# A hybrid decoder layer on eight cores: first chunks by k pairs, a mixer in plain fp32, paired loads, a new hand-over between the blocks

## The chip, the cores and the metric

One Trainium2 chip, all 8 NeuronCores, one program on each. The metric is the device time in microseconds (us) of the slowest core. Each core owns 128 of the 1024 tokens, and computes besides them the 128 tokens before its own (the halo), since the attention window reaches back that far; no core talks to another.

## The reference

```python
D_MODEL, SEQ, D_FF, WINDOW, HEAD_DIM = 1024, 1024, 2816, 128, 64
def swiglu(h, w_gate_up, w_down):
    g, u = jnp.split(h @ w_gate_up, 2, axis=-1)
    return (jax.nn.silu(g) * u) @ w_down

cond = jax.nn.silu(c)
mod = (cond @ w_ada[l] + b_ada[l])[:, None, :]
sh1, sc1, g1, sh2, sc2, g2, sh3, sc3, g3 = jnp.split(mod, N_MOD, axis=-1)
h = x * (1 + sc1) + sh1
x = layer_norm(DN_ALPHA * x + 0.5 * (1 + g1) * swiglu(h, ffn1_w_gate_up[l], ffn1_w_down[l]), ln1_g[l], ln1_b[l])
h = x * (1 + sc2) + sh2
q, k, v, u, b_gate, c_gate = jnp.split(h @ w_in[l], split_at, axis=-1)
attn_out = sliding_window_sink_attention(rope(q), rope(k), v, attn_sinks[l])
conv_out = short_gated_conv(u, b_gate, c_gate, conv_w[l])
mix = jnp.concatenate([attn_out, conv_out], axis=-1) @ w_out[l]
x = layer_norm(DN_ALPHA * x + (1 + g2) * mix, ln2_g[l], ln2_b[l])
h = x * (1 + sc3) + sh3
x = layer_norm(DN_ALPHA * x + 0.5 * (1 + g3) * swiglu(h, ffn2_w_gate_up[l], ffn2_w_down[l]), ln3_g[l], ln3_b[l])
```

All arrays are fp32. Every core reads every weight once: w_ada (1024 x 9216), two feed-forward blocks (1024 x 5632 and 2816 x 1024 each), w_in (1024 x 2304) and w_out (1024 x 1024).

## The kernel before

**Products.** A large product runs on TensorE as three passes in the type fp32r: a weight piece is split into a high and a low part, and so is the activation, and high times high, high times low and low times high are summed in PSUM (`three`, L477 to L479). ScalarE makes a piece's high part (`hi`, L827), VectorE (`lo`, L1061) or GpSimd (L1453, the pieces in `ON_POOL`) its low part. A piece is 128 x 1024 values, 512 KB, of which there are 162: 66 for feed-forward 1, 26 for the mixer, 66 for feed-forward 2, and 4 late quarter strips of w_ada.

**Stages.** Feed-forward 1 goes through 11 chunks `c` of 256 hidden columns, each with 4 gate/up pieces and 2 down pieces (`PER_CHUNK`), for the own tokens and then the halo's. After its layer norm, own and halo, the mixer's projections follow (q, k and v, b, u and c), attention, the short convolution and w_out; then the second norm, feed-forward 2 for the own tokens alone, and the third norm. `layer_norm` (L1160 to L1186) multiplies by the gate row, adds the residual and finds the inverse root by three Newton steps of one-column instructions. TensorE transposes the rows after each norm, and `modulate`, `h_step` make the high and low parts of the next activations (L1134, L1135).

**The conditioning.** w_ada comes as 34 half strips of 1 MB. A strip's 8 row blocks are multiplied by the condition and added up, the first on ScalarE (L877), the others on VectorE (`products`, L1075, 128 x 512 each); TensorE sums over the partitions (`sum_strip`, L517, L521). Feed-forward 1's first pass needs the two shift and two scale strips.

**Transfers and order.** The sync engine issues all weight loads in one written order, `load_piece` (L431) and `load_half` (L438). Up to feed-forward 2 there are 7 slots for raw pieces (`RAW_SLOTS`) and three for half strips; in feed-forward 2 the strips' room becomes 12 more raw slots. A load into a slot waits until the piece that was there has its low part:

```python
RAW_SLOTS = 7
def slot_at(i):
    return i % RAW_SLOTS if i < FIRST_WIDE else (RAW_SLOTS + i - FIRST_WIDE) % WIDE_SLOTS
```

High and low parts have 12 slots (`SPLIT_SLOTS`), freed when TensorE has used a piece. No scheduler is involved: each engine's order is the order in which its program is written.

## Time and profile before

| | |
|---|---|
| three timed runs | 489.24, 490.64, 493.14 us (median 490.64) |
| profiled execution, span of the slowest core (core 7) | 487.7 us (the eight cores: 483.0 to 487.7) |
| profiled execution's own time | not listed apart from its span; the median is 2.9 us above the span |
| TensorE busy | 391.4 us (80%) in 1782 instructions |
| VectorE busy | 398.5 us (82%) in 542 |
| ScalarE busy | 220.8 us (45%) in 320 |
| GpSimd busy | 146.5 us (30%) in 60 |
| read from HBM | 121.97 MB, 251 GB/s over the span |

The chain of work that ended last is VectorE for 45% of the span, TensorE for 37%, issue 7% and transfers 6%. In all rows of the profile PE is TensorE's matmul side, PEld its weight loads, DVE is VectorE, ACT ScalarE, POOL GpSimd and SP the sync engine; PEclk is the clock granted to TensorE as a share of full speed.

### The profile page before, as it was taken

The numbers are of one execution on the slowest core, as the hardware profiler recorded it, in microseconds if no ns is written. First come the engines' busy times: TensorE is split into PE (matmuls) and PEld (weight loads), VectorE is DVE, ScalarE is ACT, GpSimd is POOL, SyncE is SP. The second block draws the span as 40 slices with busy tenths as digits, with TensorE's granted clock in tenths as the row PEclk, the third lists the DMA queues.
The fourth block names the chain that finished last, engine by engine and source line by source line (L and its number), as shares of the span: only waits on it lengthen the run. The fifth ranks groups of instructions, "written<-read, shape, count | busy, mean of one in ns | idle before, by whom it ended". The sixth has DMA issues, their size and how long they took to land.

```text
span 487.7 us, 5193 instructions; the slowest of 8 cores (483.0 to 487.7 us)
## 1 busy us (share of the span) xinstructions
PE 391.4 (80%) x1782; PEld 311.2 (64%) x1782; DVE 398.5 (82%) x542; ACT 220.8 (45%) x320; POOL 146.5 (30%) x60
## 2 busy tenths in 40 slices
PE   0315569989988999997997978979739889999990
PEld 0314447768867877885875767977427667777770
DVE  2489799898996987899969997897887777978827
ACT  1143652454451534633433453354626565677610
POOL 0114350413412314214134562605732121132110
PEclk9998579999998999999999798999868898999996
DMA  8979989999999989999919147108999989999001
GB/s 226 337 240 320 318 275 257 328 330 314 343 322 335 324 253 300 318 323 297 320 57 300 56 135 240 58 16 274 344 327 292 305 255 282 320 334 341 16 0 43
DMA packets 29429, 122.84 MB, mean 252 GB/s; under 512 B 3529, under 2 KB 3785, under 8 KB 25051
## 3 DMA queue, kind: packets, MB, share of 16 engines
q1 hardware_dynamic: 29232, 122.37, 77.9%
q8 instruction: 14, 0.23, 0.2%
q10 hardware_dynamic: 171, 0.14, 0.1%
q14 instruction: 12, 0.10, 0.1%
HBM read 121.97 MB, written 0.52 MB: 251 GB/s over the span
## 4 chain that ended last, share of the span: by engine, by line
DVE 45%; PE 37%; issue 7%; DMA 6%; ACT 3%; DVEq 0%; SPq 0%; ACTq 0%
DVE acc L1075 15%; PE banks L477 12%; PE banks L478 11%; PE banks L479 11%; DVE w_lo L1061 9%; DMA arena<-strips_dram 6%; ACT w_hi L827 2%; DVE x_own L1168 2%; DVE h_lo L1135 1%; DVE a_lo L1157 1%; DVE sg L1352 1%; DVE h_hi L1134 1%; DVE ln_s L1170 1%; DVE x_own L1201 1%; DVE x_halo L1168 1%
## 5 line engine op out<-in xcount | busy, mean ns | idle before, releaser
L1453 POOL TENSOR_TENSOR w_lo<-raw,w_hi 128x1024 fp32r<-128x1024 f32 x46 | 120.3, 2634 | 275.8 <-ACT w_hi L827 275.8
L1075 DVE SCALAR_TENSOR_TENSOR acc<-arena,cond,acc 128x512 f32<-128x512 f32 x119 | 129.1, 1085 | 26.0 <-ACT acc L877 13.6
L827 ACT ACTIVATE w_hi<-raw 128x1024 fp32r<-128x1024 f32 x127 | 126.8, 1055 | 28.5 <-PE banks L479 18.6
L477 PE MATMUL banks<-w_hi,h_hi 128*128 128x512 f32 (+1 forms) x304 | 123.8, 407 | 15.9 <-DVE h_lo L1135 13.8
L479 PE MATMUL banks<-w_hi,h_lo 128*128 128x512 f32 (+1 forms) x304 | 120.4, 396 | 0.0
L478 PE MATMUL banks<-w_lo,h_hi 128*128 128x512 f32 (+1 forms) x304 | 120.3, 396 | 0.0
L1061 DVE TENSOR_TENSOR w_lo<-raw,w_hi 128x1024 fp32r<-128x1024 f32 x81 | 107.8, 1346 | 10.5 <-ACT w_hi L827 10.5
L477 PEld LDWEIGHTS banks<-w_hi,h_hi 128*128 128x128 f32 x304 | 59.7, 196 | 31.2 <-issue 13.9
L477 PE MATMUL banks<-w_hi,a_hi 128*128 128x512 f32 x140 | 60.9, 435 | 18.5 <-DVE a_lo L1157 18.2
L479 PEld LDWEIGHTS banks<-w_hi,h_lo 128*128 128x128 f32 x304 | 59.5, 196 | 12.3
L478 PEld LDWEIGHTS banks<-w_lo,h_hi 128*128 128x128 f32 x304 | 59.8, 197 | 11.1
L833 ACT ACTIVATE sg<-banks 128x256 f32<-128x256 f32 x33 | 12.7, 384 | 102.1 <-PE banks L479 102.1
L478 PE MATMUL banks<-w_lo,a_hi 128*128 128x512 f32 x140 | 58.3, 416 | 0.0
L479 PE MATMUL banks<-w_hi,a_lo 128*128 128x512 f32 x140 | 57.8, 413 | 0.0
L477 PEld LDWEIGHTS banks<-w_hi,a_hi 128*128 128x128 f32 x140 | 28.2, 201 | 29.8 <-DVE a_lo L1157 23.0
L1453 POOL TENSOR_TENSOR w_lo<-arena,w_hi 128x1024 fp32r<-128x1024 f32 x10 | 25.9, 2606 | 44.5 <-ACT w_hi L827 44.5
L827 ACT ACTIVATE w_hi<-arena 128x1024 fp32r<-128x1024 f32 x31 | 31.7, 1054 | 16.0 <-PE banks L479 12.9
L1061 DVE TENSOR_TENSOR w_lo<-arena,w_hi 128x1024 fp32r<-128x1024 f32 x21 | 30.5, 1476 | 9.0 <-ACT w_hi L827 9.0
L479 PEld LDWEIGHTS banks<-w_hi,a_lo 128*128 128x128 f32 x140 | 28.4, 203 | 6.6
L478 PEld LDWEIGHTS banks<-w_lo,a_hi 128*128 128x128 f32 x140 | 28.4, 203 | 5.2
L503 PE MATMUL banks<-ident,x_own 128*128 128x128 f32 x24 | 6.1, 426 | 23.7 <-DMA x_halo<-x_dram 15.6
L521 PE MATMUL banks<-ident,acc 128*128 128x128 f32 x48 | 8.6, 310 | 17.1 <-DVE affine L1100 17.1
(136 smaller groups left out, 375.1 us busy)
## 6 DMA issues: line engine op xcount, KB each, us to landing
raw<-weights_dram SPq DMA_DIRECT2D x131, 512.0 KB, 7.9
arena<-strips_dram SPq DMA_DIRECT2D x34, 1024.0 KB, 9.7
arena<-weights_dram SPq DMA_DIRECT2D x31, 512.0 KB, 7.4
x_own<-x_dram SPq DMA_DIRECT2D x1, 512.0 KB, 11.3
x_halo<-x_dram SPq DMA_DIRECT2D x1, 512.0 KB, 12.0
out_dram<-x_own SPq DMA_DIRECT2D x2, 256.0 KB, 2.1
prod<-mask_dram SPq DMA_DIRECT2D x1, 128.0 KB, 2.1
gate_row<-rows_dram ACTq DMA_DIRECT2D x1, 72.0 KB
```

The source lines that it names most:

```text
L477: pe.matmul(ps, st_hi, mv_hi, start=first, stop=False)
L478: pe.matmul(ps, st_hi, mv_lo, start=False, stop=False)
L479: return pe.matmul(ps, st_lo, mv_hi, start=False, stop=last)
L503: mm = pe.transpose(b[:, P * d:P * d + P], x[tile][:, at:at + P], ident[:])
L521: mm = pe.transpose(sum_bank[:, P * d:P * d + P], a[:, P * d:P * d + P], ident[:])
L827: act.activation(w_hi[:, n % SPLIT_SLOTS, :], raw_place(n), ACT.Copy).then_inc(s_hi, 1)
L833: act.activation(sg[:, g % 2, :], gu_bank(g)[:, 0:CHUNK], ACT.Silu).then_inc(s_sg, 1)
L1061: dve.tensor_tensor(w_lo[:, s, :], raw_place(n), w_hi[:, s, :].bitcast(F32), ALU.subtract).then_inc(s_lo_v, 1)
L1075: dve.scalar_tensor_tensor(a, part[:, k, :], c, a, ALU.mult, ALU.add).then_inc(s_acc, 1)
L1134: step(dve.tensor_copy(hi, h_tmp(e)))
L1168: step(dve.scalar_tensor_tensor(x[tile][:, at[i]], x[tile][:, at[i]], ALPHA, tmp[:, at[i]], ALU.mult, ALU.add))
L1453: pool.tensor_tensor(w_lo[:, s, :], raw_place(n), w_hi[:, s, :].bitcast(F32), ALU.subtract).then_inc(s_lo_p, 1)
```

## The change

The new kernel computes the same and reads the same weights. What differs:

1. **w_ada by units.** It is stored transposed, in 72 units of 128 x 1024 (512 KB). The condition is spread over all partitions once, and `sum_unit` (L1281) multiplies a unit by it and adds up along the row in one VectorE instruction with an accumulated output; the shift, scale and gate values then lie by column, without TensorE. The first chunks use only the units that their k pair needs.
2. **First chunks by k pairs.** The gate and up products of the first `FIRST` = 4 chunks, own and halo, stand in eight PSUM banks at once, and run as four rounds, one for each pair of row blocks k. The loads come in the same order: four units, then four pieces, four times.
3. **The mixer in plain fp32.** Its 26 pieces are no longer split; `direct` multiplies the raw piece by the unsplit activation. High and low parts are made of the feed-forward pieces alone, the low ones all on VectorE; GpSimd has no work.
4. **Raw slots and paired loads.** 16 slots, handed out by `raw_slots` and released by the low part, a unit's sum, or the product that used the raw piece. In both feed-forward blocks two items go in one transfer of 1 MB (`load_list`).
5. **Ends of the blocks.** The last two chunks of feed-forward 1 run own, own, halo, halo. The last two down halves of feed-forward 2 (`last_down`) are used unsplit. The first norm takes its inverse root by a polynomial step, the second and third by ScalarE's square root, a reciprocal and one Newton step; the second norm's sums come in three parts.
6. **The hand-over to feed-forward 2.** Before the transposes TensorE runs 9 products whose result is not used (`keep_busy`) and two of the norm's spread rows; the rows' high and low parts are made in quarters, in turn by VectorE and ScalarE.

The core of the diff:

```diff
+FIRST = 4
+FIRST_BANKS = (6, 0, 1, 2, 3, 7, 4, 5)
+LAG0 = FC - 2
...
-RAW_SLOTS = 7
-WIDE_SLOTS = RAW_SLOTS + STRIP_SLOTS * STRIP // PIECE
+RAW_SLOTS = 16
+AHEAD = 12
...
+    for i in range(GU):
+        out += first_units(i) + first_pieces(i)
+    out += BETWEEN[:2 * FIRST] + with_units(FIRST, EARLY_UNITS[:LEAD])
+    for c in range(FIRST, LAG0):
+        out += with_units(c + 1, loop_units(c))
...
+def load_list():
+    out, i = [], 0
+    while i < len(STREAM):
+        two = 2 * GU * FIRST <= i < AT[MIXER[0]] - 1 or AT[MIXER[-1]] < i < len(STREAM) - 2
+        out.append(tuple(STREAM[i:i + 1 + two]))
+        i += 1 + two
+    return out
...
+            for i in range(GU - 1):
+                pe.wait_ge(s_h, 2 * i + 2)
+                for p in range(2 * FIRST):
+                    gate_up(p, range(2 * i, 2 * i + 2))
...
+            def direct(ps, tile, n, width, k, k_in_piece):
+                w_raw = raw_place(n).rearrange("p (k n) -> p k n", n=width)[:, k_in_piece]
+                return pe.matmul(ps, mixer_h(tile, k), w_raw, start=k == 0, stop=k == KT - 1)
...
+            def last_down(p, i):
+                pe.wait_ge(s_alast, 1)
+                wait_loaded(pe, LAST_DOWN[i])
+                for f in range(FT):
+                    mm = pe.matmul(down_banks(p)[i], last_act[:, f, :], raw_place(LAST_DOWN[i])[:, HALF * f:HALF * (f + 1)],
+                                   start=False, stop=f == FT - 1)
...
+            def keep_busy():
+                pe.wait_ge(s_rowuse, 4)
+                wait_lo(pe, SECOND[0])
+                hi, lo = w(SECOND[0], HALF)
+                for i in range(BUSY):
+                    pe.matmul(gu_bank(G2), hi[:, 0, 0:P], hi[:, 1], start=True, stop=True)
...
+            def sum_unit(n):
+                wait_loaded(dve, n)
+                u = n - N_PIECES
+                dve.scalar_tensor_tensor(raw_place(n), raw_place(n), 1.0, cond_row[:], ALU.mult, ALU.mult,
+                                         accum_out=sums[:, u:u + 1]).then_inc(s_unit, 1)
...
-        @block.gpsimd
-        def _(pool):
-            for n in sorted(ON_POOL):
-                pool.wait_ge(s_hi, n + 1)
-                s = n % SPLIT_SLOTS
-                pool.tensor_tensor(w_lo[:, s, :], raw_place(n), w_hi[:, s, :].bitcast(F32), ALU.subtract
-                                   ).then_inc(s_lo_p, 1)
```

Three places of the new order. First VectorE at the program's start. Before, the products of the first strips (`acc`, in `arena`), the sums that TensorE left in a bank, and the split of the first activations:

```order
L1075 SCALAR_TENSOR_TENSOR acc<-arena,cond,acc 128x512 x14
L1098 TENSOR_REDUCE mod_sum<-banks_7 128x4
L1100 TENSOR_TENSOR affine<-mod_sum,cols 128x4
L1098 TENSOR_REDUCE mod_sum<-banks_7 128x4
L1102 SCALAR_TENSOR_TENSOR affine<-mod_sum,cols 128x4
L1075 SCALAR_TENSOR_TENSOR acc<-arena,cond,acc 128x512 x3
L1134 CAST h_hi<-gate_row 128x4x128
L1135 TENSOR_TENSOR h_lo<-gate_row,h_hi 128x4x128
```

and now:

```order
L1281 SCALAR_TENSOR_TENSOR raw,sums<-raw,cond_row 128x1024 x2
L1298 SCALAR_TENSOR_TENSOR affine<-sums,consts 128x1
L1300 TENSOR_TENSOR affine<-sums,consts 128x1
L1329 TENSOR_SCALAR gate_row<-gate_row,affine 128x256
L1281 SCALAR_TENSOR_TENSOR raw,sums<-raw,cond_row 128x1024
L1335 TENSOR_TENSOR h_hi_lo<-gate_row,h_hi_lo 128x256
L1281 SCALAR_TENSOR_TENSOR raw,sums<-raw,cond_row 128x1024
L1298 SCALAR_TENSOR_TENSOR affine<-sums,consts 128x1
L1300 TENSOR_TENSOR affine<-sums,consts 128x1
L1329 TENSOR_SCALAR gate_row<-gate_row,affine 128x256
L1335 TENSOR_TENSOR h_hi_lo<-gate_row,h_hi_lo 128x256
L1275 TENSOR_TENSOR w_lo<-raw,w_hi 128x1024 x4
```

The first four pieces' low parts now stand behind four sums and eight small instructions, where 14 products, their sums and three products more stood ahead of the first activation.

Second, VectorE in one chunk of feed-forward 1, from a chunk's first sum or strip product to its last low part. Before:

```order
L1075 SCALAR_TENSOR_TENSOR acc<-arena,cond,acc 128x512 x2
L1061 TENSOR_TENSOR w_lo<-raw,w_hi 128x1024
L1075 SCALAR_TENSOR_TENSOR acc<-arena,cond,acc 128x512
L1061 TENSOR_TENSOR w_lo<-raw,w_hi 128x1024
L1075 SCALAR_TENSOR_TENSOR acc<-arena,cond,acc 128x512
L1153 TENSOR_TENSOR prod<-sg,banks_5 128x256
L1157 TENSOR_TENSOR a_lo<-banks_7,a_hi 128x256
L1075 SCALAR_TENSOR_TENSOR acc<-arena,cond,acc 128x512
L1061 TENSOR_TENSOR w_lo<-raw,w_hi 128x1024
L1075 SCALAR_TENSOR_TENSOR acc<-arena,cond,acc 128x512
L1061 TENSOR_TENSOR w_lo<-raw,w_hi 128x1024
```

and now:

```order
L1281 SCALAR_TENSOR_TENSOR raw,sums<-raw,cond_row 128x1024
L1275 TENSOR_TENSOR w_lo<-raw,w_hi 128x1024 x2
L1366 TENSOR_TENSOR prod<-sg,banks_5 128x256
L1370 TENSOR_TENSOR a_lo<-banks_7,a_hi 128x256
L1281 SCALAR_TENSOR_TENSOR raw,sums<-raw,cond_row 128x1024
L1275 TENSOR_TENSOR w_lo<-raw,w_hi 128x1024
L1281 SCALAR_TENSOR_TENSOR raw,sums<-raw,cond_row 128x1024
L1275 TENSOR_TENSOR w_lo<-raw,w_hi 128x1024
L1370 TENSOR_TENSOR a_lo<-banks_7,a_hi 128x256
L1366 TENSOR_TENSOR prod<-sg,banks_5 128x256
```

(two sums and two low parts follow). A chunk has five sums and six low parts, where it had seven to twelve strip products of half the width and four low parts, the other two being GpSimd's.

Third, TensorE at the hand-over from the mixer to feed-forward 2. Before, the last passes of w_out, then the transposes of the normalised rows and the first gate/up passes:

```order
L477 MATMUL banks2_3<-w_hi,h_hi 128x512
L478 MATMUL banks2_3<-w_lo,h_hi 128x512
L479 MATMUL banks2_3<-w_hi,h_lo 128x512
L503 MATMUL banks0_1<-ident,x_own 128x128 x8
L477 MATMUL banks4_5<-w_hi,h_hi 128x512
```

and now (w_out's last four row blocks in three column parts, `x_halo` holding the attention's output by then):

```order
L948 MATMUL banks2_3<-raw,x_halo 128x512 x4
L948 MATMUL banks2_3<-raw,x_halo 128x256 x4
L948 MATMUL banks0_1<-raw,x_halo 128x256 x4
L891 MATMUL banks4_5<-w_hi 128x512 x9
L626 MATMUL banks2_3<-rows_hl,pick 128x512 x2
L612 MATMUL banks0_1<-consts,x_own 128x128 x4
L612 MATMUL banks6_7<-consts,x_own 128x128 x4
L571 MATMUL banks4_5<-w_hi,h_hi_lo 128x512
```

The nine unused products and the two spread rows stand between w_out and the transposes, while the norm is computed on VectorE and ScalarE.

## Rows read from the trace of the kernel before

**Rows 1.** The page's second part, the span in 40 slices of 12.2 us.

```profile
...
PE   0315569989988999997997978979739889999990
...
DMA  8979989999999989999919147108999989999001
GB/s 226 337 240 320 318 275 257 328 330 314 343 322 335 324 253 300 318 323 297 320 57 300 56 135 240 58 16 274 344 327 292 305 255 282 320 334 341 16 0 43
...
```

**Rows 2.** Busy time by stage: start, feed-forward 1, mixer, feed-forward 2.

```profile
...
0.00:61.00 61.00, 20.01 (x73) 16.19 (x74) 39.36 (x49) 21.11 (x34) 14.78 (x10) 0.89 0.90 288
61.00:249.00 188.00, 174.85 (x767) 139.65 (x766) 169.64 (x210) 82.15 (x117) 54.97 (x21) 0.97 0.95 305
257.00:363.00 106.00, 83.64 (x487) 69.30 (x485) 92.81 (x171) 45.79 (x80) 52.46 (x20) 0.90 0.58 192
363.00:452.00 89.00, 82.72 (x330) 63.45 (x331) 71.20 (x68) 59.04 (x73) 19.45 (x8) 0.92 0.95 304
...
```

**Rows 3.** The same view, two stretches chosen for their transfers.

```profile
...
250.00:345.00 95.00, 82.15 (x488) 68.15 (x487) 80.96 (x153) 42.95 (x78) 39.27 (x16) 0.95 0.46 154
100.00:170.00 70.00, 64.64 (x291) 52.49 (x290) 63.01 (x80) 30.77 (x43) 19.22 (x8) 0.98 0.99 329
...
```

**Rows 4.** The DMA queue's waits: for what, us in total, times, longest.

```profile
...
SPq L431 <- DVE w_lo L1061: 133.9, 76, 10.2
SPq L431 <- POOL w_lo L1453: 114.4, 37, 11.7
...
```

**Rows 5.** One line's durations in ns, min/median/max, the strip products.

```profile
...
L1075 DVE SCALAR_TENSOR_TENSOR acc<-arena,cond,acc x119: 739/752/2958, 9.8 to 248.5; 128x512 f32<-128x512 f32 x119
...
```

**Rows 6.** The same for the low parts of split pieces.

```profile
...
L1061 DVE TENSOR_TENSOR w_lo<-raw,w_hi x81: 1205/1220/3423, 59.7 to 463.3; 128x1024 fp32r<-128x1024 f32 x81
...
```

**Rows 7.** TensorE in time: start, duration, line; passes and one fp32 product.

```profile
...
35.76 0.76 PE L477 MATMUL banks<-w_hi,h_hi 128*128 128x512 f32 x1 [4.42 <-DVE h_lo L1135]
...
55.75 0.63 PE L478 MATMUL banks<-w_lo,h_hi 128*128 128x512 f32 x1
56.18 0.63 PE L479 MATMUL banks<-w_hi,h_lo 128*128 128x512 f32 x1
...
77.16 0.39 PE L478 MATMUL banks<-w_lo,h_hi 128*128 128x512 f32 x1
77.39 0.39 PE L479 MATMUL banks<-w_hi,h_lo 128*128 128x512 f32 x1
...
84.22 1.02 PE L517 MATMUL banks<-acc,ones 128*128 128x512 f32 x2
...
```

**Rows 8.** VectorE's lines in the mixer, 257 to 363 us.

```profile
...
L1061 DVE TENSOR_TENSOR w_lo<-raw,w_hi 128x1024 fp32r<-128x1024 f32 x9 | 12.4, 1394 | 0.0
L1352 DVE SCALAR_TENSOR_TENSOR sg<-arena,cols,sg 128x128 f32<-128x128 f32 x8 | 8.8, 1106 | 0.3
L1091 DVE SCALAR_TENSOR_TENSOR acc<-raw,cond,acc 128x512 f32<-128x512 f32 x7 | 5.3, 751 | 0.4
L1135 DVE TENSOR_TENSOR h_lo<-arena,h_hi 128x512 fp32r<-128x512 f32 x4 | 4.8, 1197 | 0.1
L1134 DVE CAST h_hi<-arena 128x512 fp32r<-128x512 f32 x4 | 3.9, 976 | 0.1
L1168 DVE SCALAR_TENSOR_TENSOR x_own<-x_own,arena 128x512 f32<-128x512 f32 x2 | 3.6, 1814 | 0.1
...
```

**Rows 9.** In time: first norm, feed-forward 2's first pass, last norm.

```profile
...
259.28 0.69 DVE L1167 TENSOR_TENSOR arena<-banks,gate_row 128x512 f32<-128x512 f32 x1
...
363.94 0.77 PE L477 MATMUL banks<-w_hi,h_hi 128*128 128x512 f32 x1 [1.89 <-DVE h_lo L1135]
...
475.36 0.69 DVE L1167 TENSOR_TENSOR gate_row<-banks,gate_row 128x512 f32<-128x512 f32 x1 [1.83 <-PE banks L479]
476.09 0.69 DVE L1168 SCALAR_TENSOR_TENSOR x_own<-x_own,gate_row 128x512 f32<-128x512 f32 x1
```

**Rows 10.** A line over the whole span: busy us, mean ns, idle before.

```profile
...
L1075 DVE SCALAR_TENSOR_TENSOR acc<-arena,cond,acc 128x512 f32<-128x512 f32 x119 | 129.1, 1085 | 26.0 <-ACT acc L877 13.6 <-issue 6.3 <-DMA arena<-strips_dram 3.5
...
```

More of the change, by code:

```diff
@@ new lines, in units, with ffn2_order @@
+def units(stage, kind):
+    return [unit(stage, kind, k) for k in range(KT)]
+EARLY_UNITS = units(0, GATE) + units(1, SH) + units(1, SC) + units(1, GATE)
+LEAD = 4
+IN_LOOP = 5
+LATE = [u for k in range(KT) for u in (unit(2, SH, k), unit(2, SC, k))]
+END_UNITS = EARLY_UNITS[LEAD + IN_LOOP * (LAG0 - FIRST):]
+GATE2 = units(2, GATE)
+BUSY = 9
+OUT_ORDER = [*range(PAIRS, KT), *range(PAIRS)]
+def ffn2_order():
+    out = gate_pieces(0, 1)
+    for c in range(1, FC):
+        out += gate_pieces(c, 1) + down_pieces(c - 1, 1)
+    return out
@@ new lines, with raw_slots, ends @@
+RELEASED = release_table()
+def raw_slots():
+    mixer = {n: AT[MIXER[0]] + i for i, n in enumerate(MIXER_ENDS)}
+    held, slot, before = [None] * RAW_SLOTS, {}, {}
+    def ends(j):
+        return -1 if held[j] is None else mixer.get(held[j], AT[held[j]])
+    for load in LOADS:
+        w = len(load)
+        s = w * min(range(RAW_SLOTS // w), key=lambda j: max(ends(w * j + i) for i in range(w)))
+        for i, n in enumerate(load):
+            slot[n], before[n], held[s + i] = s + i, held[s + i], n
+    return slot, before
@@ L104, with raw_count @@
+RAW_SLOT, RAW_BEFORE = raw_slots()
+def raw_count(n):
+    load = LOAD_OF[n]
+    same = [a for a in LOADS if len(a) == len(load) and RAW_SLOT[a[0]] == RAW_SLOT[load[0]]]
+    return same.index(load) + 1
+COL_BADA = 0
+COL_LN = COL_BADA + N_UNITS
 COL_TAPS = COL_LN + 32
@@ L468, in _ @@
+            for items in LOADS[rows_at:]:
+                load(items)
             for i in range(2):
@@ new lines, in sum_units, with group, first_affine @@
+            def sum_units(ns):
+                for n in ns:
+                    sum_unit(n)
+            def group(stage, kind, ks=slice(0, KT)):
+                at = KT * (3 * stage + kind)
+                return [a[:, first + at + ks.start:first + at + ks.stop] for a, first in ((sums, 0), (cols, COL_BADA))]
+            def first_affine(k):
+                ks = slice(k, k + 1)
+                dve.wait_ge(s_unit, 2 * k + 2)
+                s, b = group(0, SC, ks)
+                step(dve.scalar_tensor_tensor(affine[:, 0, 0, ks], s, 1.0, b, ALU.add, ALU.add), False)
+                s, b = group(0, SH, ks)
+                dve.tensor_tensor(affine[:, 0, 1, ks], s, b, ALU.add).then_inc(s_aff0, 1)
@@ L1308, in _ @@
+            ln_scale(1)
+            normalise(1, HALO)
             roped = [0]
@@ L1457, in weight_pieces, with gained @@
-def weight_pieces(w1, d1, w_in, w_out, w2, d2, w_ada):
+            gain, bias = (bank[0], bank[1]), (bank[7], gu_bank(G2 + FC - 2))
+            halves = [slice(HALF * i, HALF * (i + 1)) for i in range(2)]
+            def gained(i):
+                at = halves[i]
+                step(dve.scalar_tensor_tensor(x[OWN][:, at], x[OWN][:, at], s[:, 12:13], gain[i][:], ALU.subtract, ALU.mult),
+                     False)
+            dve.wait_ge(s_row, 9)
+            late_scale(3, lambda: [gained(i) for i in range(2)])
@@ L1459, in pieces, with weight_items @@
+            dve.wait_ge(s_row, 10)
+            for i, at in enumerate(halves):
+                dve.scalar_tensor_tensor(x[OWN][:, at], x[OWN][:, at], s[:, 17:18], bias[i][:], ALU.mult, ALU.add
+                                         ).then_inc(s_store, 1)
+def weight_items(w1, d1, w_in, w_out, w2, d2, w_ada):
     def pieces(w, tiles):
```

1698 lines of the change are left out of this document (917 added, 781 removed).

## The prediction

> **What bounds the kernel now.** I read the 40 slices first [rows 1]. Each slice has the tenths of TensorE, the share of the DMA engines and their rate. TensorE hardly works in the first four slices, while the transfers are full from the first on; both are high from slice 6 to 20; between slices 21 and 28 the rate falls to 16 to 135 GB/s in several slices; and the last three have nothing to transfer. So there are three holes, and between them two resources that are both near their limit. The table by stage says the same in sums [rows 2]: 20.0 us of TensorE in the first 61; 174.9 of 188 in the rest of feed-forward 1, with transfers at 0.95; in the mixer 83.6 of 106, VectorE 92.8 and transfers at 0.58; in feed-forward 2 82.7 of 89 and 0.95. A full stretch moves 329 GB/s [rows 3], the stretch 250 to 345 only 154. That hole is not a lack of bandwidth: the load queue waits 133.9 us for VectorE's low parts and 114.4 for GpSimd's [rows 4], since seven raw slots are freed by them.
>
> **The transfers after the change.** 162 pieces less the four late quarters, and 72 units, are 230 items of 524,288 bytes, with the rows and constants 122.0 MB, as much as before. At 329 GB/s this is 371 us; the first slice moved 226 for 329, so 12.2 x (1 - 226/329) = 4 us are lost at the start. With some 14 us behind the last item (its products and the end, below) the transfers alone allow 389 us. Nothing in the change lowers this floor; all it can do is keep the queue from stopping.
>
> **The start.** The first gate/up pass is at 35.8 us [rows 7] since all 8 row blocks of two strips must be multiplied first. Now it needs x, four units and one piece, 3.7 MB or 11 us behind the 4 of the start, then a high part and a low part at 1.22 us [rows 6]: 18 us. A pass follows the last by 0.427 us at the lower clock of 1.2 GHz, 55.75 to 56.18, and by 0.23 at 2.4 GHz, 77.16 to 77.39 [rows 7]; I take 0.2265 of a longer stretch. A round of 8 items takes 12.8 us to come, its 48 passes 10.9, and VectorE's four sums, four low parts and small steps about 12. One sum of 128 x 1024 has no row with an accumulator. Twice the 0.752 of a 128 x 512 strip product [rows 5] is 1.5; a two-source operation of 1024 columns takes 1.22. I take 1.28, near the row of the same width; the ends are 1.22 and, were an element to take two cycles, twice that less a start, 2.35 (a rival). Transfers set the rounds, so the fourth round's pieces are in at 4 + 3 + 51 = 58 us. The seven downs that follow it and their transposes are 12 passes each, and passes still in the queue before them make it 35 us more: four chunks of own and halo are done at about 93 (TensorE alone: 18 + 288 x 0.2265 + 2 = 85).
>
> **The other chunks of feed-forward 1.** A chunk has 72 passes or 16.3 us, with two transposes 16.8; 11 items or 17.5 us of transfers; and on VectorE 5 x 1.28 + 6 x 1.22 + 4 x 0.42 = 15.4. Transfers lead by little. Five chunks are 88 us, to 181. The last two chunks' own passes, 16.3 + 2, bring the first norm to 200 instead of 259.3 [rows 9]: a gain of 59. All low parts now lie on VectorE; were they not covered by the 17.5, each would add its 1.22. That TensorE and the transfers both stand within 1 us of each other costs something wherever one waits for the other: 5 us in all.
>
> **The mixer.** From the first norm to feed-forward 2's first pass it takes 104.6 us now, 259.3 to 363.9 [rows 9]. VectorE is the engine with the most to do, 92.8 us in that window [rows 2]. Of this fall away: nine low parts, 12.4 [rows 8]; the late strip products, 5.3; the split of the activations for own and halo, 4.8 for the low parts and 3.9 for the high ones (all [rows 8]). Several rows there are stretched: 1814 ns for an add that takes 0.69 at the end of the kernel, when GpSimd rests, and 1106 for 128 columns [rows 8, 9]. GpSimd is busy for 52.5 us of this window [rows 2] and has nothing to do afterwards; I put the stretch in all rows at 16 us, from 6 adds at 1.08 and 8 convolution steps at 0.7 (1.1 less some 0.4 for their width), and the rest for small ones. The shorter inverse root saves 3. New are eight low parts for feed-forward 2, 9.8, and 16 sums, 20.5. 92.8 - 12.4 - 5.3 - 8.7 - 16 - 3 + 9.8 + 20.5 = 78. VectorE waited 13 of the 106 us; I leave 5 of them: 83. TensorE's work doesn't shrink: one fp32 product of 512 columns takes 0.86 (two records of 0.59 that end 1.02 after the first began, so 0.43 apart [rows 7]), against 0.68 for three passes. q, b and the two halves of w_out are 32 such products and k and v 16 of half the width, 34 us; u and c are 64 of 130 columns, 14. With the 16 us of the halo's last chunks beside the first norm it is 64 and stays under 83. So feed-forward 2 starts at 283 instead of 364. The nine unused products cost nothing, since TensorE waits there for the norm anyway; if the norm were done before them, they would add 9 x 0.23 to 9 x 0.43, 2 to 4 us. The granted clock is 0.90 in this window [rows 2], and the first pass behind the hand-over took 0.77 us [rows 9], so feed-forward 2 began at the lower level; ten us of passes at that level cost 5, and I count on about half of this with the products there.
>
> **Feed-forward 2 and the end.** 111.4 us from 363.9 to 475.4 now [rows 9]. Its 396 passes, less 12 that become four fp32 products, are 87 us, the transposes and these products 6: 93. By 283 the queue can have moved 92 MB; the rest takes 92 us, so both end near 376. I add 3 for the clock and 5 for 12 products waiting in turn at the start, where one row block's high and low parts follow the other: 384, that is 101 us. From there the end takes 487.7 - 475.4 = 12.3 now; the shorter root saves about 1.5: 11.
>
> **The sum.** 200 + 83 + 101 + 11 = 395, plus 5 for feed-forward 1's two equal limits and 5 for those of feed-forward 2: a span of 405. The median stands 2.9 above the span of the profile, so **408 us**, against 490.64. The low end is the floor of the transfers, 389 + 2.9 = 392.
>
> **Rivals.** *Sums at two cycles an element.* With an accumulator VectorE might take 2.35 us for a unit. A round is then 4 x 2.35 + 4 x 1.22 + 2 = 16.3 instead of 12.8, four times; a chunk 20.8 instead of 17.5, five times; the mixer 16 x 1.07 more. 14 + 16 + 17 = 47: 455 us. For it: no row has an accumulated output on this engine. Against it, and why it gets only 0.10: the strip products, with two fp32 sources in SBUF, take 0.752 for 512 columns [rows 5], where a low part takes 1.22 for 1024 [rows 6]; that is 1.5 against 1.2 for equal columns, not double. The Trainium skill, page "Vector Engine (DVE) Microarchitecture Reference", section "Points that are easy to get wrong", says that a scalar_tensor_tensor with two sources in SBUF that aren't bf16 runs at half throughput, both read ports being taken, with none left to read the accumulator. By that a sum would take the 2.35 and the kernel 455; the strip products are that form and don't show the half rate, and with the accumulator no run here shows it.
>
> *The transfers stop in the mixer as before.* The raw slots are freed now by sums, low parts and TensorE's own use, in a table; if the loads for feed-forward 2 wait for VectorE there, the hole of 250 to 345 stays: (329 - 154) x 95 us is 16.6 MB, or 50 us; less what 16 slots hold, 8.4 MB minus 3.7, some 36: 444 us. For it: the high parts' 12 slots are the same. Against it: 26 pieces no longer need them, and a raw slot that the mixer uses is free as soon as TensorE has read it.
>
> *VectorE becomes the bound, and the kernel slower.* It has all 130 low parts, 159 us at 1.22. Its 398.5 without the strip products' 129.1 [rows 10], 102 low parts at 1.35 [rows 8] and what falls away in the mixer (33) leave some 95, so 254 without the sums. If a sum takes c, its work is 254 + 72 c, and with 25 of waits it passes 490 at c = 2.9. The strip products' longest was 2.96 for half the width and their mean 1.085 [rows 5, 10], stretched well over 0.752; that was beside GpSimd, which now rests. At c = 3.2 it would be 254 + 230 + 25 = 509 us.
>
> **How the numbers follow.** The forecast, whose own range is 392 to 428, gets 0.75; the sums at two cycles 0.10; the transfers that stop 0.10; no change 0.02, if several of these come in part; slower 0.03. A range of 392 to 446 takes in the second rival and leaves out the first, the slower one, no change, and some 0.05 of the forecast at its ends. Faster by over 1% gets 0.95, within 1% (about what can be told from no change here) 0.02, slower 0.03.
>
> **What would show it.** In the profile after: the first pass near 18 us; the first norm near 200; a sum at 1.2 to 1.5 us; low parts all near 1.22 and adds in the mixer near 0.7, with no GpSimd; no slice of the transfers under 250 GB/s before the last; feed-forward 2's first pass near 283, and a granted clock of 1.0 soon behind it. The prediction is wrong if the sum is over 2 us, if slices in the mixer fall to 150 GB/s again, or if TensorE waits in the first rounds for something other than transfers.

## The result and the profile after

391.44 us median (391.26 to 408.52), against 490.66 before (with the profiled execution; 490.64 without it): ratio 0.798, with an interval of 0.795 to 0.801. The forecast was 408 with a range of 392 to 446. The direction was right; the time lies just under the range, and 16.6 us under the forecast. The profiled execution has a span of 389.5 us (core 2; all cores 385.6 to 389.5), 1.9 under the median.

In many executions of the experiments some dies ran feed-forward 2, and in some runs a part of feed-forward 1, at a granted clock of 0.81 to 0.84, with passes 0.26 us apart instead of 0.2265, so beside a median time stands the median span of the cores that kept the clock; for the changed kernel this is 387.6 on the first chip, 388.5 and 392.4 on two others.

The slices, 9.7 us each, answer to [rows 1]. Of the three holes the one in the mixer is gone; the start's is down to two slices, and the end is left:

```profile
...
PE   4279797999999999999999999999998999999992
...
PEclk9869999999999999999999999999999999999997
DMA  8899999999999999999999999999999999999901
GB/s 194 317 338 336 330 337 314 331 353 342 331 348 347 333 347 325 343 340 350 342 329 323 316 324 285 312 339 308 340 320 328 342 336 350 347 349 344 346 20 54
...
```

By stage (start; rest of feed-forward 1; mixer; feed-forward 2; and the whole stretch of full transfers), with the columns of [rows 2]:

```profile
...
0.00:61.00 61.00, 42.81 (x164) 32.72 (x164) 42.94 (x79) 23.82 (x30) 0.20 (x4) 0.92 0.96 309
61.00:200.00 139.00, 138.07 (x627) 112.90 (x628) 119.64 (x192) 68.54 (x97) 0.00 (x0) 1.00 1.00 340
200.00:284.00 84.00, 82.58 (x437) 60.76 (x435) 71.66 (x174) 33.90 (x77) 0.00 (x0) 1.00 0.99 319
284.00:379.00 95.00, 93.92 (x421) 75.77 (x422) 86.41 (x106) 63.39 (x83) 0.00 (x0) 1.00 0.90 310
10.00:370.00 360.00, 343.39 (x1596) 272.99 (x1595) 316.51 (x538) 185.31 (x278) 0.00 (x0) 0.99 0.99 334
...
```

TensorE did 42.8 us of work in the first 61, where it did 20.0. In the mixer it is busy for 82.6 of 84, and the transfers move 319 GB/s where they moved 192. In feed-forward 2 it is busy for 93.9 of 95. Over 360 us the queue moved 334 GB/s; the prediction used 329.

In order of time, TensorE's first pass, VectorE's first step of the first norm, feed-forward 2's first two passes, and the first step of the last norm, which answer to [rows 7, 9]:

```profile
...
21.46 0.77 PE L571 MATMUL banks<-w_hi,h_hi_lo 128*128 128x512 f32 x1 [9.10 <-DVE w_lo L1275]
...
199.72 0.70 DVE L1382 TENSOR_TENSOR banks<-banks,gate_row 128x512 f32<-128x512 f32 x1 [0.86 <-PE banks L573]
...
283.98 0.47 PE L571 MATMUL banks<-w_hi,h_hi_lo 128*128 128x512 f32 x1 [0.51 <-DVE h_hi_lo L1360]
284.29 0.40 PE L572 MATMUL banks<-w_lo,h_hi_lo 128*128 128x512 f32 x1
...
378.79 0.70 DVE L1382 TENSOR_TENSOR banks<-banks,gate_row 128x512 f32<-128x512 f32 x1 [4.11 <-PE banks L699]
```

So the first norm comes 59.6 us earlier than before, the mixer takes 84.3 us instead of 104.7, feed-forward 2 94.8 instead of 111.4, and the end 10.7 instead of 12.3: 59.6 + 20.4 + 16.6 + 1.6 = 98.2, the whole difference of the two spans. Some 3 of the 16.6 belong to the core that was profiled before: on its seven other cores feed-forward 2 took 107.4 to 108.1 us.

VectorE's two large groups, over the whole span, answer to [rows 5, 6, 10]:

```profile
...
L1275 DVE TENSOR_TENSOR w_lo<-raw,w_hi 128x1024 fp32r<-128x1024 f32 x130 | 154.1, 1221 | 15.0 <-ACT w_hi L1007 14.2
...
L1281 DVE SCALAR_TENSOR_TENSOR raw<-raw,cond_row 128x1024 f32<-128x1024 f32 x72 | 86.6, 1220 | 12.5 <-DMA raw<-weights_dram 12.2
...
L1281 DVE DVE_READ_ACCUMULATOR raw<-raw,cond_row 128x1 f32 x72 | 5.9, 82 | 0.0
...
```

A sum takes 1.220 us, as long as a low part, and its read of the accumulator another 0.08 that the next instruction hides. In the mixer the rows that were stretched [rows 8] are not any more: the convolution step of 128 columns has 351 ns for 1106, the add of 512 columns 687 for 1814:

```profile
...
L1613 DVE SCALAR_TENSOR_TENSOR sg<-gate_row,consts,sg 128x128 f32<-128x128 f32 x8 | 2.8, 351 | 0.3
...
L1383 DVE SCALAR_TENSOR_TENSOR x_own<-x_own,banks 128x512 f32<-128x512 f32 x3 | 2.1, 687 | 0.1
...
```

TensorE's waits from 140 us to feed-forward 2's first pass (for what, us in total, times, longest) come to 2.1 us:

```profile
...
PE banks L571 <- DVE a_lo L1370: 0.9, 1, 0.9
PE banks L612 <- DVE x_own L1341: 0.7, 1, 0.7
PE banks L571 <- DVE h_hi_lo L1360: 0.5, 1, 0.5
```

The chain of work that ended last says the same: it goes over transfers up to 139 us, and from 142 us on over TensorE, without a transfer in it, to the second norm at 275.1 (start, duration, what):

```profile
...
117.31 21.74 DMA raw<-weights_dram
...
141.78 0.50 PE banks L571
...
264.45 10.53 PE banks L948 x32
275.11 0.71 DVE banks L1382
...
```

The load queue still waits for VectorE's low parts as long as before [rows 4], but with 16 slots this is the wait of a full queue: the transfers are at 0.99.

```profile
...
SPq L515 <- DVE w_lo L1275: 132.4, 49, 10.1
...
SPq L545 <- DVE raw L1281: 37.0, 21, 5.5
...
```

### The profile page after: what moved, and what is told of

It is laid out like the page before. It is cut to its first block, busy times and chain, and to the rows that moved or that the text cites. A ratio compares the mean times of both kernels' runs of the same rounds, so it can differ in the third digit from the quotient of the medians.

```text
span 389.5 us, 4825 instructions; the slowest of 8 cores (385.6 to 389.5 us)
## 1 busy us (share of the span) xinstructions
PE 360.3 (93%) x1653; PEld 283.3 (73%) x1653; DVE 328.3 (84%) x563; ACT 192.0 (49%) x289; POOL 0.2 (0%) x4
## 4 chain that ended last, share of the span: by engine, by line
PE 58%; DMA 26%; DVE 8%; SPq 4%; ACT 1%; issue 1%; DVEq 0%; ACTq 0%
DMA raw<-weights_dram 26%; PE banks L571 14%; PE banks L573 14%; PE banks L572 14%; PE banks L586 5%; PE banks L842 4%; SPq L545 4%; PE banks L948 3%; DVE w_lo L1275 3%; PE banks L653 1%; ACT w_hi L1007 1%; DVE raw L1281 1%; DVE x_own L1383 1%; DVE banks L1382 1%; DVE ln_s L1387 1%
## 5 line engine op out<-in xcount | busy, mean ns | idle before, releaser
L1275 DVE TENSOR_TENSOR w_lo<-raw,w_hi 128x1024 fp32r<-128x1024 f32 x130 | 154.1, 1221 | 15.0 <-ACT w_hi L1007 14.2
L571 PE MATMUL banks<-w_hi,h_hi_lo 128*128 128x512 f32 x264 | 106.4, 403 | 13.8 <-DVE w_lo L1275 13.2
L573 PE MATMUL banks<-w_hi,h_hi_lo 128*128 128x512 f32 x264 | 103.9, 393 | 0.0
L572 PE MATMUL banks<-w_lo,h_hi_lo 128*128 128x512 f32 x264 | 103.6, 392 | 0.0
L1281 DVE SCALAR_TENSOR_TENSOR raw<-raw,cond_row 128x1024 f32<-128x1024 f32 x72 | 86.6, 1220 | 12.5 <-DMA raw<-weights_dram 12.2
L571 PEld LDWEIGHTS banks<-w_hi,h_hi_lo 128*128 128x128 f32 x264 | 50.1, 190 | 25.9 <-issue 16.0
L573 PEld LDWEIGHTS banks<-w_hi,h_hi_lo 128*128 128x128 f32 x264 | 50.0, 189 | 10.9
L572 PEld LDWEIGHTS banks<-w_lo,h_hi_lo 128*128 128x128 f32 x264 | 50.2, 190 | 9.7
L1019 ACT ACTIVATE a_hi<-banks 128x256 fp32r<-128x256 f32 x32 | 12.2, 381 | 26.7 <-PE banks L653 24.2
L1370 DVE TENSOR_TENSOR a_lo<-banks,a_hi 128x256 fp32r<-128x256 f32 x32 | 13.5, 422 | 8.0 <-ACT a_hi L1019 7.4
L586 PE MATMUL banks<-raw,h_own 128*128 128x512 f32 (+1 forms) x48 | 18.1, 523 | 0.0
L1366 DVE TENSOR_TENSOR prod<-sg,banks 128x256 f32<-128x256 f32 x33 | 13.7, 415 | 4.1 <-ACT sg L1013 3.3
L842 PE MATMUL banks<-h_own,raw 128*128 128x130 f32 x128 | 15.1, 277 | 0.0
```

The costliest lines, as they stand in the source:

```text
L571: pe.matmul(ps, st_hi, mv_hi, start=first, stop=False)
L572: pe.matmul(ps, st_hi, mv_lo, start=False, stop=False)
L573: return pe.matmul(ps, st_lo, mv_hi, start=False, stop=last)
L586: return pe.matmul(ps, mixer_h(tile, k), w_raw, start=k == 0, stop=k == KT - 1)
L842: mm = pe.matmul(bank[6 + i % 2][:, 2 * P * m:2 * P * m + P + 2], w_raw[:, k % 4, at], h_own[:, k, :], start=k == 0, stop=k == KT - 1)
L1275: dve.tensor_tensor(w_lo[:, s, :], raw_place(n), w_hi[:, s, :].bitcast(F32), ALU.subtract).then_inc(s_lo, 1)
```

## The experiments

Eighteen kernels ran. Where two or more stand together, the later edits include the earlier ones as said. The expectations name theories: A, two limits a few us apart; B, TensorE alone; C, the transfers alone. After the first four, theory A' was that VectorE sets the mixer with TensorE close behind. After the eighth came theory T: the queue sets when feed-forward 2 can begin, TensorE how long it takes.

**The order of the units (e1).**

```diff
-    for i in range(GU):
-        out += first_units(i) + first_pieces(i)
+    out += [u for i in range(GU) for u in first_units(i)]
+    out += [n for i in range(GU) for n in first_pieces(i)]
```

> The first sixteen units are all loaded ahead of the first sixteen pieces, instead of four units and four pieces in turn; nothing else is moved. The first pass then waits for twelve more transfers, some 19 us: near 40 us instead of 21.5. Theory A (two limits a few us apart: the transfers are full to 370 us, TensorE without a gap from 90 us on): the end comes later by 19 less the 5 us that TensorE idled between 21 and 200, so +12 to +16, near 405. Theory B (TensorE alone is the limit): the same or +19. Theory C (the transfers alone are the limit): +0 to +3, since the bytes and their order of use are the same.

434.25 us median on a chip with the lower clock; the two cores that kept it had 408 and 411, 20 to 23 more than the changed kernel's. The first norm, ahead of which the clock was full on the core profiled, came at 221.1 instead of 199.7: 21.4 later, with a first pass only 16.5 later (38.0). So it isn't theory C, it is more than theory A's 12 to 16, and B's 19 is nearest. The rest of it is the queue, which stands still when its slots are full of units (shares and rates by slice; slices 4 to 7):

```profile
...
DMA  8996643999999999999999999999989999999001
GB/s 208 335 340 213 196 120 127 284 338 344 341 336 343 344 341 336 330 345 324 345 342 337 325 311 324 328 316 299 335 297 321 332 348 352 344 341 330 3 0 49
...
```

VectorE could have summed them: it stood idle for 18 us, since its written order, which this run leaves as it was, has the first pieces' low parts behind the fourth sum:

```profile
...
36.65 1.23 DVE L1275 TENSOR_TENSOR w_lo<-raw,w_hi 128x1024 fp32r<-128x1024 f32 x1 [18.05 <-ACT w_hi L1007]
...
```

So the run shows what it costs when the load order and VectorE's order part; both orders moved together are not tested. TensorE's wait for low parts (us in total, times, longest) was 31.0 where the changed kernel's is 13.2:

```profile
...
PE banks L571 <- DVE w_lo L1275: 31.0, 6, 24.7
...
```

**Less work on each side (e2 to e8).** The one-pass mixer and the half bytes:

```diff
-                return pe.matmul(ps, mixer_h(tile, k), w_raw, start=k == 0, stop=k == KT - 1)
+                return pe.matmul(ps, mixer_h(tile, k).bitcast(mybir.dt.bfloat16)[:, 1::2], w_raw.bitcast(mybir.dt.bfloat16)[:, 1::2], start=k == 0, stop=k == KT - 1)
...
+                elif at > AT[MIXER[-1]]:
+                    sp.dma_start(raw_place(n), t["weights"][P * at:P * at + 2 * P].rearrange("(p s) n -> p s n", s=2)[:, 0, :]
+                                 ).then_inc(s_pair[RAW_SLOT[n] // 2], 16)
...
```

> The mixer's products read only the upper halves of the fp32 words as bf16, in one pass instead of four (q, k, v, b, u, c and w_out; the output is coarser). TensorE loses about 35 of 360 us. Theory A: the transfers can't come faster, so the end moves by 3 to 8 us only, to 383 to 388, and TensorE's gaps grow in feed-forward 2. Theory B: -30 to -35, to 357 to 361. Theory C: no change within 1 us.

> In feed-forward 2 only the first item of each pair is transferred (the second keeps what lay in its slot, so half of these weights are left out); all instructions but the transfers' size stay. 15.7 MB fewer, 47 us of the queue. Theory A: TensorE has no gap there, so 0 to -3 us. Theory B: the same, 0. Theory C: -30 to -47.

> Both of the two before together. Theory A: each limit hid the other, so the sum is far more than its parts: -28 to -36, 355 to 363. Theory B: the same as with the one-pass mixer alone. Theory C: the same as with half the bytes alone.

Medians of 415.88, 423.05 and 415.01, all with cores at the lower clock. Cores with the full one: 386.7 for the one-pass mixer (six cores) and 386.5 for both (18 cores; its fastest execution took 390.48). So 27 us of TensorE (333.7 busy in that execution, for 360.3) and 47 us of the queue together were worth 1 to 2 us, beside 387.6 and 388.5 of the changed kernel on two other chips. Theory A falls, which wanted 28 to 36 for both; B falls with the one-pass mixer, where it wanted 30 to 35, and C with the half bytes, where it wanted 30 to 47. With half the bytes alone no core kept the clock throughout, but cores 2 and 3 did in feed-forward 2. On core 2, its first pass and the last norm:

```profile
...
298.89 0.47 PE L574 MATMUL banks<-w_hi,h_hi_lo 128*128 128x512 f32 x1 [0.52 <-DVE h_hi_lo L1363]
...
393.67 0.70 DVE L1385 TENSOR_TENSOR banks<-banks,gate_row 128x512 f32<-128x512 f32 x1 [4.11 <-PE banks L702]
```

That is 94.8 us, as with all the bytes: feed-forward 2 has TensorE's length.

VectorE was the next suspect. The late sums over 64 columns, alone, with the one-pass mixer, and with half the bytes as well, and the changed kernel beside them:

```diff
-                dve.scalar_tensor_tensor(raw_place(n), raw_place(n), 1.0, cond_row[:], ALU.mult, ALU.mult,
+                short = slice(0, 64 if n in LATE else PIECE)
+                dve.scalar_tensor_tensor(raw_place(n)[:, short], raw_place(n)[:, short], 1.0, cond_row[:, short], ALU.mult, ALU.mult,
```

> The changed kernel itself, on the chip of the three kernels beside it, as what they are compared with: 391 if the granted clock is 0.98 as before, more where it is lower. First norm at 200, feed-forward 2's first pass at 284, last norm at 379.

> The sixteen late units are summed over 64 of their 1024 columns only (the rest of these sums is left out), so VectorE has some 18 us less in the mixer; all is loaded as before. Theory A', formed after the one-pass and half-bytes kernels (VectorE sets the mixer and TensorE stands 2 us behind it; TensorE sets feed-forward 2, the transfers and TensorE feed-forward 1): the mixer, 83 us, becomes shorter by 0 to 3 us, and no other stage. Theory V (VectorE alone sets the mixer): 15 to 18 us shorter.

> Short late sums and the one-pass mixer together: 18 us less on VectorE and 35 less on TensorE. Theory A': now the mixer becomes shorter by 12 to 18 us, and feed-forward 2 longer by most of it, since the transfers still end near 370: the whole moves by 2 to 8 us. Theory V: the mixer as with the short sums alone.

> Short late sums, one-pass mixer and half the bytes in feed-forward 2. Theory A': the mixer 12 to 18 us shorter and feed-forward 2 still 95 us, so the whole is 12 to 18 us less than the changed kernel. If the three limits were independent of each other, one of the three alone would already have given this.

392.98, 402.41, 403.64 and 390.97 us median; cores with the clock 388.5, 388.5, 388.4 and 387.8. The short sums alone went as expected, the mixer being 84.2 to 84.3 us on all eight cores as in the control, so VectorE alone does not set it and theory V falls. With the others theory A' falls too: with 24 us less on TensorE and 13 less on VectorE in the mixer, feed-forward 2's first pass came at 281.4 (median of the eight cores 281.1), and the control's near 282.5. The run with all three, mixer and feed-forward 2, same columns:

```profile
...
200.00:284.00 84.00, 58.71 (x318) 40.97 (x317) 58.62 (x180) 37.01 (x81) 0.00 (x0) 0.78 0.95 312
284.00:379.00 95.00, 93.90 (x418) 75.25 (x417) 85.06 (x101) 61.77 (x80) 0.00 (x0) 1.00 0.55 150
...
```

Neither engine is busy for more than 59 of 84 us, but the transfers are at 0.95. The chain of work that ended last says what held there (start, duration, what):

```profile
...
256.59 13.49 DMA raw<-weights_dram
...
270.10 1.07 ACT w_hi L1010
...
272.33 0.70 DVE banks L1386
...
```

The second norm's first step, at 272.3, waits for a low part of a feed-forward 2 piece that stands ahead of it on VectorE, and that for a transfer that ends at 270. This is theory T. In the changed kernel itself no transfer stands in this part of the chain: TensorE brings the second norm's first step there to 275.1, and the queue would allow it some 3 us sooner.

**Fewer bytes ahead of feed-forward 2 (e9, e14).**

```diff
+                if n in LATE or n in SECOND[:AHEAD]:
+                    sp.dma_start(raw_place(n)[:, 0:HALF], t["weights"][P * at:P * at + P, 0:HALF]).then_inc(s_raw[RAW_SLOT[n]], 16)
...
-BUSY = 9
+BUSY = 36
```

(the last two lines in e14 alone)

> As the run with all three, and besides only the first halves of the sixteen late units and of the twelve feed-forward 2 pieces that are loaded during the mixer are transferred (the rest is left out): 28 x 0.262 = 7.3 MB or 22 us of the queue less ahead of feed-forward 2. Theory T, formed after that run (the transfers hold the mixer too: its pieces and those whose low parts stand ahead of the second norm on VectorE land near 270 us whatever the engines do): feed-forward 2's first pass comes at 260 to 270 instead of 281, its length stays 95 us, and the whole is 11 to 20 us below the run with all three. Rival theory D (the mixer's chain of dependent steps, from one engine to the next, takes its 80 us by itself): 0 to -3 us.

> As the run with fewer late bytes, with 36 unused products in place of 9, to cover the 5.5 us in which TensorE still waited behind them. Theory T and the clock by the hand-over: feed-forward 2's first pass at 270 again, but 95 us long instead of 110, so 376 to 381 in all. If the lower clock there has another cause: 390 to 393 again.

Feed-forward 2's first pass came 11 us earlier:

```profile
...
270.49 0.76 PE L576 MATMUL banks<-w_hi,h_hi_lo 128*128 128x512 f32 x1 [0.30 <-DVE h_hi_lo L1366]
271.05 0.63 PE L577 MATMUL banks<-w_lo,h_hi_lo 128*128 128x512 f32 x1
...
```

but 392.06 and 407.57 us in all, since nearly all cores ran feed-forward 2 at the lower clock (0.81 in the traces); more unused products did not help this. The cores that kept it, told from their mean clock of 0.95 to 0.97, had 373 and 377 us, and 373.9 to 378.2 (eight cores, median 375.0): 13 less than the run with all three. In the profiled execution of e14, core 6 had the lower clock in feed-forward 1 alone. Its first norm, feed-forward 2's first pass and the last norm:

```profile
...
213.60 0.70 DVE L1388 TENSOR_TENSOR banks<-banks,gate_row 128x512 f32<-128x512 f32 x1 [1.84 <-PE banks L578]
...
284.34 0.47 PE L576 MATMUL banks<-w_hi,h_hi_lo 128*128 128x512 f32 x1 [0.51 <-DVE h_hi_lo L1366]
...
379.11 0.70 DVE L1388 TENSOR_TENSOR banks<-banks,gate_row 128x512 f32<-128x512 f32 x1 [4.11 <-PE banks L704]
...
```

The mixer takes 70.7 us there, for 82.6 in the run with all three (same view, core 2), and feed-forward 2 still 94.8: theory T. The 22 us taken from the queue gave 11 to 13, so behind it the engines' own chain is next, about ten us further; in the chain of the profiled core of e9 no transfer stands between 214 and 270 us.

**The slots (e10).**

```diff
-RAW_SLOTS = 16
+RAW_SLOTS = 8
```

> The changed kernel with 8 raw slots in place of 16, nothing else. If the depth of the slots is what keeps the queue full (the part of the change that closed the hole of the kernel before, where 7 slots gave 154 GB/s in the mixer): the DMA share falls under 0.8 in the mixer and feed-forward 2's first pass comes 15 to 40 us later, 405 to 430 in all. If the plain fp32 mixer alone closed the hole, since its pieces need no high and low part: 0 to +5.

448.56 us median; cores with the clock 438.9, so 50 more than the changed kernel's. Feed-forward 1, mixer and feed-forward 2:

```profile
...
21.00:207.00 186.00, 176.33 (x768) 141.91 (x768) 152.69 (x251) 82.29 (x114) 0.00 (x0) 0.98 0.96 316
207.00:328.00 121.00, 92.10 (x437) 65.97 (x435) 73.08 (x174) 34.27 (x76) 0.00 (x0) 0.89 0.63 217
328.00:434.00 106.00, 99.31 (x421) 77.70 (x422) 86.77 (x106) 64.39 (x83) 0.00 (x0) 0.97 0.88 297
...
```

The mixer takes 121 us, with the queue at 0.63 and 217 GB/s: the hole of the kernel before [rows 3], with the plain fp32 mixer in place. So the fp32 products alone don't close it, and the depth is needed; whether the depth alone would do, with the mixer's pieces split as before, no run shows. It cost more than the 15 to 40 expected, since both feed-forward blocks became longer as well, by 8 and 10 us (medians of the cores).

**GpSimd (e12).**

```diff
+ON_POOL = {down_piece(c, f) for c in range(FC) for f in range(FT)} | {*SECOND[:4]} | {down_piece(c, 1, 1) for c in range(FC - 1)}
...
+                    pool.tensor_tensor(w_lo[:, s, :], raw_place(n), w_hi[:, s, :].bitcast(F32), ALU.subtract
+                                       ).then_inc(s_lo_p, 1)
...
             def lo(n):
+                if n in ON_POOL:
+                    return
...
```

> 36 of the 130 low parts on GpSimd, as in the kernel before: both down pieces of each feed-forward 1 chunk, the second ones of feed-forward 2 and its first four pieces. VectorE loses 36 x 1.22 = 44 us of work. If the two engines disturb each other as the rows of the kernel before suggest: low parts on VectorE at 1.3 to 1.5 us in the mean, sums at 1.3 to 1.8, GpSimd's at 2.6, and the whole 3 to 15 us slower, since VectorE was not the limit in feed-forward. If VectorE's load is what limits: faster by 2 to 5 us.

413.07 us median, cores with the clock 398.2: 6 to 11 more than the changed kernel's on other chips. On VectorE 36 fewer low parts, yet the others are longer, and the sums too (core 2):

```profile
...
L1289 DVE TENSOR_TENSOR w_lo<-raw,w_hi 128x1024 fp32r<-128x1024 f32 x94 | 120.3, 1319 | 10.7 <-ACT w_hi L1010 10.6
...
L1295 DVE SCALAR_TENSOR_TENSOR raw<-raw,cond_row 128x1024 f32<-128x1024 f32 x72 | 99.9, 1413 | 9.5 <-DMA raw<-weights_dram 9.1
L1269 POOL TENSOR_TENSOR w_lo<-raw,w_hi 128x1024 fp32r<-128x1024 f32 x36 | 99.7, 2788 | 280.3 <-ACT w_hi L1010 280.3
...
```

94 x 0.10 + 72 x 0.19 = 23 us of the 44 are lost again by the stretch, and GpSimd's own take 2.8 us each. On the other cores the low parts took 1.29 to 1.48 us and the sums 1.40 to 1.45. VectorE still has some 21 us less to do, so its load is not what makes the kernel slower; most of the 6 to 11 us lie ahead of the first norm, and which wait makes them is not shown.

**Pairs, longer sums (e15, e16).** `two = False` in `load_list`; and in `sum_unit` ahead of the sum

```diff
+                step(dve.tensor_scalar(raw_place(n), raw_place(n), 1.0, None, ALU.mult))
```

> Every item by a transfer of its own of 512 KB, instead of two in 1 MB in the feed-forward blocks; order and slots stay. If the pairs raise the rate from 329 to about 338 GB/s: the first norm comes 4 to 6 us later, 395 to 398 in all. If the rate doesn't depend on it: the same within 1 us.

> Each sum is preceded by a pass over the same unit (times one, in place), some 1.1 us more for each of the 72: the price of the prediction's first rival. By that rival's working 47 us: 438. By the trace, where VectorE idles 24 us in feed-forward 1 and 12 in the mixer: less, 415 to 430.

Single loads: 420.95, with the first norm at 197.4 to 198.3 on the six cores of the profiled execution that kept the clock up to it, against 195.3 to 199.7 on the eight cores with pairs. Two cores that kept the clock to the end had 388.0 and 393.3. The pairs do raise the rate: on the same chip, over the same stretch of feed-forward 1, with pairs (e3, core 0) and without (core 0):

```profile
...
61.00:195.00 134.00, 133.75 (x610) 109.29 (x609) 117.18 (x189) 67.28 (x96) 0.00 (x0) 1.00 1.00 341
...
```

```profile
...
61.00:195.00 134.00, 133.08 (x605) 108.40 (x604) 115.41 (x186) 66.52 (x95) 0.00 (x0) 1.00 1.00 330
...
```

In the time of the first norm they are worth nothing that shows. Longer sums: 441.49, no core at the full clock. The added pass took 0.69 us, not 1.1:

```profile
...
L1281 DVE TENSOR_SCALAR raw<-raw 128x1024 f32<-128x1024 f32 x72 | 49.4, 686 | 10.3 <-DMA raw<-weights_dram 10.0
...
```

so 49 us more on VectorE made the first norm 28 us later (227.5) and the mixer 4 longer. Much of the 28 is the clock, which was 0.82 from 143 us on: the two cores of the single loads that had 0.84 in the mean up to the first norm had it at 212.6 and 213.3, so some 14 are the sums' own, an estimate. The rival's place was right (feed-forward 1), its 17 in the mixer not.

**The unused products (e11, e13, e17, e18).** `keep_busy()` left out, twice; and twenty such products alone in the kernel before, ahead of its `turn_rows((2, OWN, 0))`.

> Without the nine unused products at the hand-over. If they hold the granted clock (the prediction's 3 us): feed-forward 2 begins with passes 0.43 apart, and the last norm comes 2 to 5 us later. If they only fill a wait: the same within 1 us, with passes 0.23 apart from the first on.

> The kernel before with one thing of the change: 20 products whose result is not used, ahead of the transposes at its hand-over to feed-forward 2 (it waits 11 us there). If holding TensorE busy there is what sets the granted clock of feed-forward 2: its 111 us become 96 to 103, and the whole 8 to 15 us less than the kernel before. If the clock of feed-forward 2 comes from elsewhere (waits for its own pieces, the chip): 0 to -3, or +1 to +3 for the products themselves.

> The changed kernel again, as the comparison for the run without the unused products, on the same chip. 391 to 393 with clocks of 0.98 if the chip grants it, as on the two chips so far.

> Without the nine unused products. If the products hold the clock of feed-forward 2: 402 to 406 again on every core, with passes 0.26 apart, while the changed kernel beside it has cores at 386 to 391. If the 13 us were the chip's: the two have the same time and the same share of cores with the lower clock.

Without them 405.33, all cores at 0.92 to 0.94; this looked like 13 us. Beside the changed kernel on one chip it is not: 407.63 with and 408.61 without, and the cores that kept the clock 392.4 and 392.6. Feed-forward 2 from 288 us on, in the changed kernel on core 0, and on core 4:

```profile
...
288.00:385.00 97.00, 95.05 (x416) 76.06 (x415) 85.74 (x104) 63.34 (x81) 0.00 (x0) 0.98 0.90 301
...
```

```profile
...
288.00:385.00 97.00, 96.85 (x377) 79.42 (x377) 79.94 (x92) 58.80 (x74) 0.00 (x0) 0.81 0.88 295
...
```

and without the products on core 0:

```profile
...
288.00:379.00 91.00, 89.36 (x400) 71.74 (x399) 80.70 (x97) 58.73 (x75) 0.00 (x0) 1.00 0.92 311
...
```

The products are worth 0.2 us there; the clock of 0.81 comes with and without them. It came on 22 of 56 cores with and on 46 of 64 without, counted over all executions. On the chip of the first run without them, where all 32 cores had it, the kernel with GpSimd (e12), which has the products, kept the clock on 50 of 72 cores, and e9, which has them too, on 2 of 32. So whether the products make the lower clock rarer is left open. In the kernel before, twenty of them gave a ratio of 0.999 (0.997 to 1.002): on core 2 they ended at 355 us and TensorE waited 2.9 and 1.9 us behind them, so feed-forward 2 began at 0.43 us per pass as it had.

## Why the prediction was right and where it failed

- **What bounds the kernel**: right. The hole in the mixer is closed and the start's is smaller; undone one at a time, the load order of the units costs 21 us, with VectorE's order left as it is, and the depth of the slots 50. The two are not independent of the rest of the change, so they aren't shares of the 99. No run takes the split mixer or the strips back, and none takes the gain in feed-forward 2 apart.
- **The start**: first pass 21.5, not 18. The first sum began when its unit came, at 11.5, and four sums and steps stand ahead of the first low part. The queue set the rounds as worked out, but one sign of being wrong was met in part: ahead of the third and fourth round TensorE waited 2 us for VectorE, whose low part stood behind the round's sums:

```profile
...
47.83 0.47 PE L571 MATMUL banks<-w_hi,h_hi_lo 128*128 128x512 f32 x1 [2.04 <-DVE w_lo L1275]
...
61.05 0.47 PE L571 MATMUL banks<-w_hi,h_hi_lo 128*128 128x512 f32 x1 [2.09 <-DVE w_lo L1275]
...
```

- **The other chunks**: first norm forecast at 200 in the milestones, 199.7 measured, and that is in part luck. The start was 3.5 late, and from 61 to 200 us the queue moved 340 GB/s where 329 was assumed, which is worth 4.6 us there (an estimate). Transfers lead to 140 us, as forecast, and from there TensorE does. The 5 us for two equal limits added in the sum did not come.
- **The mixer**: 83 forecast, 84.3 measured, by luck. I had VectorE lead with 78 us; it has 71.7, and the short sums show that it does not set the stage. TensorE has 82.6, where I had 64. The products that I counted came as worked out (34.1, 14.7 and 16.6 us by the starts of the passes), but attention's products, the transposes, the spread rows and the unused products, 17.2 us together, were put at nothing. TensorE sets the stage up to the second norm, and the norm's 8.9 us follow. The queue stands some 3 us behind, so that with both engines cut the length hardly changed.
- **Feed-forward 2**: 101, plus 5 in the sum, against 94.8. TensorE's 93 were right. The 3 for the clock, the 5 for products waiting in turn and the 5 for equal limits were not there on the profiled core: the passes are 0.23 apart from the second on, and with half its bytes taken (e3), or some of those ahead of it (e14), it is still 94.8 long. On two of the eight cores it took 96.3 with a clock of 0.98, so the clock cost 1.5 there.
- **The end**: 11 and 10.7.
- **The step that failed is the sum.** 10 us of allowance were added to its milestones, and 8 more stood within feed-forward 2, for resources that are close to each other. No row had a price for them, and the runs show none: 284.0 + 94.8 + 10.7 = 389.5, where the milestones without allowances are 200 + 83 + 93 + 11 = 387. So the 16.6 us by which the forecast was too high are the 18, and 1.0 for the gap between span and median, less these 2.5. That the slots take up such waits is in line with the run with 8 of them, where both feed-forward blocks did become longer, by 8 and 10 us.
- **The low end** was called the floor of the transfers, 389 + 2.9. It used 329 GB/s, from 70 us of the kernel before, and a gap of 2.9 between span and median that was 1.9 now. At 334 the same working gives 4 + 365 + 14 + 1.9 = 385; the transfers ended near 370, and the time behind them was 19 and not 14 us, since TensorE came last. Why the queue moves more at the same share is known in part: the pairs are worth 10 GB/s on one chip, but on the chip of e17 it moved 331 to 336 with pairs. So the range ended where a mis-sized rate put it, 0.6 us above the result.
- **Rivals**: a sum takes 1.22 us, so the first and third have no cause here. The Trainium skill, page "Vector Engine (DVE) Microarchitecture Reference", section "Points that are easy to get wrong", has half throughput for two such sources. Read as half the rate of a low part, as in the prediction, the 72 sums, two fp32 sources in SBUF with an accumulator, at the 1.22 of a low part, do not show it; beside the one-source pass of e16, 0.69, they do take 1.8 times as long, and the section does not say which rate it halves. The second rival (a queue that stops in the mixer) did not come, but it was the nearest: with 8 slots it is there, and the mixer is 36 us longer, as I gave it, with 50 in all.
- **GpSimd's stretch**: right as a mechanism, 1814 to 687 ns; e12 brings it back in part. What share of the mixer's gain it is, no run shows.

## What to carry to other kernels

Where two or three resources are nearly even, find out first which one sets each milestone, and sum the milestones; an allowance for every pair that is close was 18 us too much here, with 16 slots between them. List all that an engine does in a stage before calling it covered: 17 of TensorE's 82.6 us in the mixer were left out, and the milestone held by luck alone. A floor needs a rate from a stretch in which nothing but that resource waits. Before an effect is put down to an edit, have the unedited kernel on the same chip: of 13 us of "saved clock" 1 was left beside it.
